# Expert layer: coefficients in halves of eight picks in every group, value rows eight gathers behind the key rows, two query heads moved on TensorE

**Profile.** The page is one execution under the profiler, slowest core; times in us unless marked ns, Lnnn a source line. Parts: engine busy times, 40 slices in busy tenths (PEclk is TensorE's granted clock), DMA queues, the critical chain, the costliest instruction groups (busy, mean ns, idle before and its releaser), DMA issues.

```text
span 2853.2 us, 26668 instructions
## 1 busy us (share of the span) xinstructions
PE 2497.1 (88%) x9074; PEld 1593.3 (56%) x9074; DVE 1649.0 (58%) x3368; ACT 866.0 (30%) x1686; POOL 1099.2 (39%) x1219
## 2 busy tenths in 40 slices
PE   8996898777779987887877779997999999998999
PEld 7864444223324754443322235886867878886687
DVE  1147766677663456666667755546635555557553
ACT  1112212212112422111212114444525444445442
POOL 0005677777774025766777762003500000023000
PEclk9998999999999999999999999998999999999999
DMA  7429999999997459999999996655035555541553
GB/s 234 140 82 358 383 403 406 409 409 405 409 409 302 133 180 372 404 406 404 409 409 405 409 383 233 191 181 164 1 105 183 192 179 182 192 144 63 167 187 118
DMA packets 322199, 766.67 MB, mean 269 GB/s; under 512 B 22065, under 2 KB 172497, under 8 KB 322065
## 3 DMA queue, kind: packets, MB, share of 16 engines
q0 software_dynamic: 150208, 546.77, 48.7%
q1 hardware_dynamic: 170576, 217.69, 23.4%
q10 hardware_dynamic: 1280, 0.50, 0.1%
HBM read 763.83 MB, written 1.05 MB: 268 GB/s over the span
## 4 chain that ended last, share of the span: by engine, by line
PE 51%; DMA 18%; DVE 17%; POOL 6%; issue 4%; ACT 3%; ACTq 0%; DVEq 0%; POOLq 0%
PE ps L288 31%; PE acc L288 18%; DMA arena<-in_peer_u,arena 15%; POOL arena L1177 6%; DVE arena L1125 5%; DMA arena<-in_peer_v,arena 3%; DVE arena L1054 1%; DVE arena L1060 1%; DVE arena L1056 1%; DVE arena L1058 1%; DVE arena L1052 1%; DVE acc L2301 1%; PE ps L1515 1%; DVE arena L1088 1%; DVE arena L1092 1%
## 5 line engine op out<-in xcount | busy, mean ns | idle before, releaser
L288 PE MATMUL acc<-arena 128*128 128x512 f32 (+2 forms) x2238 | 1044.1, 613 | 263.0 <-DMA arena<-in_peer_v,arena 129.5
L288 PEld LDWEIGHTS acc<-arena 128*128 128x128 f32 x2238 | 426.8, 203 | 860.5 <-issue 655.9
L1177 POOL DMA_INDIRECT arena<-in_peer_u,arena x512 | 485.1, 947 | 383.9 <-DVE arena L1098 176.9
L1177 POOL DMA_INDIRECT arena<-in_peer_v,arena x512 | 485.3, 948 | 187.8 <-issue 134.7
L1125 DVE CUSTOM_DVE_ANT_0 arena<-arena,ps 128x1024 f32<-128x1024 f32 x256 | 306.7, 1220 | 223.1 <-DMA arena<-in_peer_u,arena 222.1
L1125 DVE CUSTOM_DVE_ANT_0 arena<-arena,acc 128x1024 f32<-128x1024 f32 x256 | 305.6, 1219 | 179.7 <-DMA arena<-in_peer_u,arena 178.2
L318 DVE TENSOR_TENSOR lo_ring<-ring,hi_ring 128x2048 fp32r<-128x2048 f32 x132 | 301.2, 2291 | 167.0 <-ACT hi_ring L310 163.8
L288 PE MATMUL ps<-x_fm,ring 128*128 128x256 f32 (+4 forms) x1792 | 358.6, 363 | 7.3 <-ACT x_fm L1441 2.6
L288 PEld LDWEIGHTS ps<-x_fm,ring 128*128 128x128 f32 (+2 forms) x1792 | 309.1, 193 | 61.1 <-issue 11.2
L288 PE MATMUL ps<-hi_ring,x_hi 128*128 128x512 f32 x704 | 286.1, 406 | 11.8 <-DVE k_mem L1624 7.0
L288 PE MATMUL ps<-hi_ring,x_lo 128*128 128x512 f32 x704 | 276.3, 392 | 0.0
(11 more groups left out here) (363 smaller groups left out, 2247.4 us busy)
## 6 DMA issues: line engine op xcount, KB each, us to landing
ring<-in_ffn_w SPq DMA_DIRECT2D x132, 1024.0 KB, 5.5
ring<-in_peer_w_q SPq DMA_DIRECT2D x16, 1024.0 KB, 5.4
ring<-in_mlstm_w_in SPq DMA_DIRECT2D x12, 1024.0 KB, 5.2
arena<-in_peer_u,arena POOLq DMA_INDIRECT x512, 11.0
arena<-in_peer_v,arena POOLq DMA_INDIRECT x512, 11.0
ring<-in_cv_w_in SPq DMA_DIRECT2D x8, 1024.0 KB, 5.7
ring<-in_rglru_w_in SPq DMA_DIRECT2D x8, 768.0 KB, 5.9
ring<-in_w_out SPq DMA_DIRECT2D x5, 1024.0 KB, 4.9
```

Of the source, the lines that this page charges most:

```text
L288: return pe.matmul(o, l, r, start=first, stop=last)
L1177: pool.indirect_dma_start(ring_[:, g % slots, :], None, table, bass.IndirectOffsetOnAxis(ix[j % 4][:, k:k + 1].bitcast(U32), 0), element_o ...
```

**Starting point.**

| what | value |
|---|---|
| time, median of 3 | 2854.3 us |
| profiled execution: its time, its span | 2854.96 us, 2853.2 us |
| PE, DVE, ACT, POOL busy, share of the span | 88%, 58%, 30%, 39% |
| gathers of u and of v | 512 and 512 |
| chain that ended last: PE, DMA, DVE, POOL | 51%, 18%, 17%, 6% |
| gathers of layer 0, of layer 1, first to last issue | about 220 to 890 us, 1050 to 1737 us |

**Reference program.**

```python
def peer_ffn(x, w_q, subkeys, u_tab, v_tab):      # 8 heads, 128 keys, 16384 experts, top 16
    def block(xb):                                # 128 tokens
        q = (xb @ w_q).reshape(n, PEER_HEADS, 2, PEER_HALF)
        s = jnp.einsum('nhpc,pkc->nhpk', q, sk)
        sv, si = lax.top_k(s, PEER_TOPK)
        cand = sv[:, :, 0, :, None] + sv[:, :, 1, None, :]
        cand_id = si[:, :, 0, :, None] * PEER_KEYS + si[:, :, 1, None, :]
        fv, fi = lax.top_k(cand.reshape(n, PEER_HEADS, PEER_TOPK * PEER_TOPK), PEER_TOPK)
        eid = jnp.take_along_axis(cand_id.reshape(...), fi, axis=-1)
        gw = jax.nn.softmax(fv, axis=-1)
        u = u_tab[eid]
        act = jax.nn.gelu(jnp.einsum('nhkd,nd->nhk', u, xb), approximate=False)
        coef = gw * act
        return jnp.einsum('nhk,nhkd->nd', coef, v_tab[eid])
```

**Change tried.**

- Every group's coefficients are made in two halves: picks 0 to 7 after ten dot products of the group, ahead of the select of the next group; picks 8 to 15 after two dot products of the next group. The select moves from behind eight dot products to behind ten.
- Value gathers run evenly eight gathers behind those of u, through all groups.
- On TensorE and ScalarE, heads 0 and 1 of tile 1 move from ahead of the first value products to behind the first eight, ahead of the query of head 2.
- The numerators of the softmax of group j + 1 are made after the eighth diagonal of group j.

```diff
@@ pe_peer
             pe_head_of_tile(i, 1, 0)
             pe_tokens(f"xp{i}", 1)
-            for h in range(2):
-                pe_head_of_tile(i, h, 1)
-                release(f"wq{i}.{h}")
...
                     if j == 0 and k == 8:
+                        for h in range(2):
+                            pe_head_of_tile(i, h, 1)
+                            release(f"wq{i}.{h}")
                         query(2)
                         query_scores(2)
@@ coef_part
-            if 0 < j < NJ - 1:
-                return slice(0, PR_K), ""
             return (slice(0, 8), " first") if k < 8 else (slice(8, PR_K), "")
@@ act_peer (read_heads_of_tile(t) holds the reads of heads 0 and 1 that stood in the loop over t)
-                for h in range(2):
-                    o = tile_of(AC, f"pq{i}.{h}.{t}")
...
+                if t == 0:
+                    read_heads_of_tile(0)
...
-                        if j == PR_HEADS + 2:
+                        if j == PR_HEADS + 2 and k == 8:
                             act_sqrt(f"peer{i}.0", ln_std[:, 0:1])
...
                     if j == 0 and k == 7:
+                        read_heads_of_tile(1)
                         read_head(2)
-                        numerators(1)
+                    if j + 1 < NJ and k == 7:
+                        numerators(j + 1)
...
-                if j + 2 < NJ:
-                    numerators(j + 2)
@@ dve_peer
                 dve_dots(i, j, 0, 2)
                 if j:
-                    dve_coef(i, j - 1, 8 if j == 1 else 0)
+                    dve_coef(i, j - 1, 8)
                 dve_dots(i, j, 2, 4)
...
                 dve_dots(i, j, 4, 8)
-                if j in (0, NJ - 1):
-                    dve_dots(i, j, 8, 10)
-                    dve_coef(i, j)
+                dve_dots(i, j, 8, 10)
+                dve_coef(i, j)
                 if j + 1 < NJ:
                     dve_select(i, j + 1)
...
-                dve_dots(i, j, 10 if j in (0, NJ - 1) else 8, PR_K)
+                dve_dots(i, j, 10, PR_K)
@@ pool_peer
             def values(j, k):
-                if j == 0:
-                    return [k - 8] if k >= 8 else []
-                if j == 1:
-                    return [8 + k // 2] if k % 2 else []
-                at = PR_K * (j - 1) + k
-                if j < NJ - 1:
-                    return [at]
-                if j == NJ - 1:
-                    return [at + k, at + k + 1] if k < 8 else [at + 8]
-                return [at] if k >= 8 else []
+                at = PR_K * j + k - 8
+                return [at] if 0 <= at < PR_K * NJ else []
```

More of the change, by code:

```diff
@@ L1005, in numerators, with read_heads_of_tile @@
                 act.activation(ex[b], fv[b], ACT.Exp, bias=nmx[b], accum_out=sm[b]).then_inc(act_steps, AC.step(f"ex {i}.{j}"))
+            def read_heads_of_tile(t):
+                for h in range(2):
+                    o = tile_of(AC, f"pq{i}.{h}.{t}")
+                    act.copy(qT[:, h, :, tokens_of(t)], o[:, 0:256].rearrange("p (a n) -> p a n", a=2)).then_inc(act_steps, AC.step(f"read pq{i}.{h}.{t}"))
+                    o = tile_of(AC, f"ps{i}.{h}.{t}")
+                    act.copy(sc[:, t, 256 * h:256 * h + 256], o[:, 0:256]).then_inc(act_steps, AC.step(f"read ps{i}.{h}.{t}"))
             for t in range(TT):
@@ L1012, in act_peer @@
                 act_plain(f"xp{i}", t)
-                for h in range(2):
-                    o = tile_of(AC, f"pq{i}.{h}.{t}")
-                    act.copy(qT[:, h, :, tokens_of(t)], o[:, 0:256].rearrange("p (a n) -> p a n", a=2)).then_inc(act_steps, AC.step(f"read pq{i}.{h}.{t}"))
-                    o = tile_of(AC, f"ps{i}.{h}.{t}")
-                    act.copy(sc[:, t, 256 * h:256 * h + 256], o[:, 0:256]).then_inc(act_steps, AC.step(f"read ps{i}.{h}.{t}"))
+                if t == 0:
+                    read_heads_of_tile(0)
             def read_head(h):
```

**Estimate beforehand.** The prediction took the two expert stages to be bound by their gathers. Its terms, +10 us at the starts, +6 us for steady groups and 6 us recovered, summed to +10 us: 2864 us, range 2847 to 2886.

**Effect.** New time over old: 1.0051, so slower.

The changed kernel takes 2868.58 us (median of 8 runs, 2867.22 to 2869.89) beside 2854.33 us of the kernel before: ratio 1.0051, 95% interval 1.004 to 1.0062, that is 14.25 us slower. The profiled execution took 2868.66 us, its span is 2866.9 us.

The account below looks back on a forecast made before the run.

Parts of the forecast that it names:

- the predicted 10 us: Whole kernel: the forecast net slowdown, +10 us or 0.35%, giving 2864 us; slower was given a chance of 0.56.
- No gather is removed: Both expert stages: gather-bound, no gather or byte removed, so only slack transfers can be won, at most 10 us.
- The moved heads restart VectorE 10 us later in each layer: Start of each layer: tile 1's moved heads delay VectorE's restart some 10 us; 10 us of empty transfers in all.
- half of it refilled: Start of each layer: eight value gathers brought forward refill roughly half the delay, leaving about 5 us per layer.
- Each select behind ten dots and a coefficient costs next to nothing: Steady groups: head 0 already had this order and the pool stood only 2.65 us; perhaps 0.2 us each.
- 0.2 us for each steady group: Steady groups of both layers: the later select costs perhaps 0.2 us each, +6 us in the sum.
- 6 us won back where the transfers slacked: Slack slices at layer 0's start and near layer 1's end: 6 us recovered in the sum.
- The other side: Start and late slack: full-rate value gathers cover all of VectorE's stall, late slack goes too, 2846 us; faster given 0.17.

**Why the prediction was nearly right, and where it went wrong.**

The main cause: in a stage that is bound by gathers, the change makes the select of group 2, which yields that group's gather indices, come later, by two orders. Two query heads now stand ahead of the product that VectorE's restart in group 0 waits for, and group 1's first coefficients, ahead of that select, wait for a Gelu. The stages of the two layers grew by 14.4 us, all of the 14.25 us measured; with the heads put back alone they grew by 8.1 us, with the coefficients behind the select alone by 9.6 us. A third order, ten dot products instead of eight ahead of the later selects, adds little. With three orders put back (the two heads on TensorE, group 1's coefficients behind the select of group 2, the selects from group 2 on behind eight dots instead of ten), and everything else of the change kept, the kernel took 2853.81 us beside 2852.27 us of the kernel before, ratio 1.0001 (0.9992 to 1.001).

That the predicted 10 us came near the measured 14 is luck in part: the heads were put too high, and the wait in group 1, about 5 us, was not in the sum at all.

- *No gather is removed, the stage is bound by them, so the change can only win slack.* Right. In the steady stretch 78 gathers went out in 100 us before and after. Even with the three orders put back, halves and value rows eight gathers behind bring no gain that can be measured.

- *The moved heads restart VectorE 10 us later in each layer, half of it refilled: 10 us in all.* The sum of the start was about right, 5.6 us in layer 0 (338 instead of 376 GB/s over 60 us), but this step failed in its size, and in what it left out. The restart came 2.6 us later, counted from the layer's first gather (59.9 instead of 57.2 us). The prediction kept the end of the first value products where it was, at 265 us, and put the heads behind it. With the heads out of the way those products ended at 257 us. Two loads of query weights (1 MB each) that wait for these heads were issued at 261.77 instead of 235.56 us and no longer shared the transfers with the value rows; that this is the reason is inferred from the trace. Nothing shows a refill either: with the move alone, in the kernel before, VectorE restarted 2.5 us later and the transfers lost 2.5 us in layer 0. That move cost 6.8 us in all (4.0 to 9.4); put back in the changed kernel it returned about 5 us by time, 6.3 us by the stages.

- *Each select behind ten dots and a coefficient costs next to nothing, since group 0 already had that order.* This step was wrong for group 1, which it did not look at. There the coefficient waits for a Gelu that ScalarE issues only after the read of head 3's scores, and TensorE makes those after query 3 and four value products: VectorE stood 9.16 us, and the indices of group 2 were ready at 310.48 us, in the kernel before at 294.27. With that one coefficient put behind the select, in group 1 alone, the kernel took 2860.9 us instead of 2868.58 (ratios 1.0032 and 1.0051 to the kernel before), about 5 us. So the 12.6 us that the transfers lost at the two starts (5.6 in layer 0, 7.0 in layer 1) are the heads' and this wait's, about 5 to 6 us each; the prediction gave its 10 us all to the heads.

- *0.2 us for each steady group, 6 us in all.* Near in size, but most of it was not time. In the middle of the two layers the transfers lost 4.9 and 3.8 us (403 instead of 407 GB/s over 500 us, 404 instead of 407 over 520 us), 0.3 to 0.4 us a group. With the select put behind eight dots in the changed kernel, the way from group 2 to group 15 became 7.0 us shorter in the two layers together, and the way from there to the last gather 6.1 us longer, where the queue stood for value slots; so by these two traces the order is worth about 1 us. The time did not fall, since in group 1 dots 8 and 9 then came behind the select and group 2 began 4.3 us later in the two layers together. The queue's standing is no measure of the loss: in layer 0 from group 3 on it stood 31.6 us for indices (13 times, 4.8 us at most) with ten dots ahead, and at the same places 25.3 us for used key rows with eight. What ten dots did change is the queue's lead on the transfers: the median time from issue to landing fell from 11.0 to 7.2 us, while the DMA share of the steady stretch fell only from 1.03 to 1.02.

- *6 us won back where the transfers slacked.* The transfers won near that much: 3.8 us in the last 60 us of layer 0, as group 15 no longer makes up for late value rows, and 3.9 us in the slack 10 us near the end of layer 1 (409 instead of 248 GB/s). That this was time is not shown: with the three orders put back the last 60 us of layer 0 won the same 3.8 us, and the stage was as long as before (680.74 and 680.75 us).

- *The other side: value rows at full rate cover VectorE's stall.* They cover much of it, but not enough. With the old order of value gathers the changed kernel took 2908.53 us, some 40 us more. Full rate was needed for the other orders, not a gain over the old kernel.

**What to carry to other kernels.**

In a stage that is bound by transfers, ask of a reordering which queue gets a new wait ahead of the step that makes the next addresses, and check it group by group at the start, where other work stands in the same queues: an order that was free in group 0 cost 9 us of standing in group 1, and about 5 us of time over the two layers. Let address-making work fill the wait for another engine, rather than follow it. The median time from issue to landing shows how far the queue runs ahead of the transfers, not how fast the stage is: 7.2 and 10.4 us stood beside times that the intervals do not set apart. And moved work also moves the loads that wait for its buffers.

**What the runs showed that was not expected.**

The time from issue to landing followed the place of the select: 7.1 to 7.6 us in the four kernels with ten dots ahead of it in every group past group 1, 10.4 to 11.0 us in the four with eight. The page's lines for the key rows, of the changed kernel and of the one with eight dots, otherwise the same:

```profile
arena<-in_peer_u,arena POOLq DMA_INDIRECT x512, 7.2
```

```profile
arena<-in_peer_u,arena POOLq DMA_INDIRECT x512, 10.4
```

Gathers were issued 1.24 us apart (0.94 us and a gap of 0.30 us) and moved in 1.28 us (512 KB at 409 GB/s), so by this estimate a lead once lost is rebuilt by only 0.04 us a gather. That would explain why the changed kernel stays at the low level; it was not tested.

A Gelu that was ready to run stood behind a read that was not, and VectorE stood 19.13 us for it; a value gather stood 13.06 us, and the key gathers behind it waited with it (though with the old order of value gathers the queue stood 12.75 us at that place for used key rows). The Trainium skill says of this, in "PSUM — Partial Sum Buffer", section "Engine vs sequencer instructions", that the queues of ScalarE, VectorE and GpSimd are strict FIFO; the trace agrees.

The switch from Exp to Gelu on ScalarE took 1.28 us, and the activation began 0.01 us later:

```profile
277.59 1.28 ACT L1035 ACT_TABLE_LOAD   x1
278.88 0.21 ACT L1035 ACTIVATE arena<-arena 128x8 f32<-128x8 f32 x1
```

The Trainium skill, "ScalarE: Activation LUTs", section "What ACT_TABLE_LOAD costs", gives the load 1283 ns, which the trace confirms, and a drain of about 1380 ns with it, which these rows do not show.
